# W_o, residual, norm and transposes of the first eight row tiles placed between the score groups of the long dense heads

## The chip, the cores and the metric

One Trainium2 chip, eight cores, one program on all of them. Each core takes one batch row's alternate 128-row blocks: 2048 of the 4096 positions, 16 row tiles of 128. There is no exchange between cores. The metric is the device time of the slowest core in microseconds (us), the median of several executions.

On a core, TensorE (PE), ScalarE (ACT), VectorE (DVE), GpSimd (POOL) and SyncE (SP) run their own instruction streams in order; each instruction may wait on semaphores, and whatever stands behind a waiting instruction on the same engine waits with it.

## What is computed

One decoder layer. The part that matters here:

```python
out_a = dilated_attention(qa, ka, va, rel_bias)      # 8 heads
out_b = causal_block_attention(qb, kb, vb)           # 8 dense causal heads
mixed = concat([out_a, out_b], -1)                   # 1024 wide
h = h + einsum('bse,ed->bsd', mixed, w_o)
hn = rms_norm(h, norm_ffn_g)
hid = square(relu(einsum('bsd,df->bsf', hn, w_ff1)))
h = h + einsum('bsf,fd->bsd', hid, w_ff2)
```

A row's W_o product needs all 16 heads of that row, and the norm needs the whole row of the sum. The first 1024 rows of a core attend only to the first half of the keys.

## The kernel before

The work runs in stages: projections; then attention in the order given by `tiles`: eight short dense heads (first 1024 rows, M = 0), the dilated heads in far and near tiles, eight long dense heads (last 1024 rows, M = 1); then W_o with residual and norm (`order_ffn`, steps `wo`, `hx`, `htr`), then the two FFN products (`up`, `dn`). One list of steps, written by `order_attention` and `order_ffn` with the class `Order`, fixes the order on every engine: each engine walks the list and takes the steps that are its own. `O.later(n, ...)` puts a step n turns behind; one turn is one score group.

A **score group** k of a long dense head is one block of 128 keys against 1024 queries. In turn k the list holds: scores S of group k+2 (PE, L884, up to two matmuls of 512 columns into a pair of PSUM banks), the exponential E of group k (ACT, L1113, up to 128x1024, out of that pair), the mask of a diagonal block (DVE, L1331), and the value product PV of group k-3 (PE, L925, up to eight matmuls of 65 columns, into pair 2). A long head has 32 groups: 18 of full width (1024 queries), then two each of 896, 768, 640, 512, 384, 256 and 128 queries; eight heads make 256 groups. At a head's end DVE divides by the denominators (L1346, L1348), and after every second head PE turns the result around (`tq`, eight transposes, L935) and DVE copies it (`tc`, L1355).

The dense heads' scores rotate over three pairs of banks:

```python
SPA = (0, 1)
SPB = (0, 1, 3)
```

With three pairs S of group k+2 waits for E of group k-1; the dilated heads use two pairs (SPA), where S of group k+2 waits for E of group k. Both waits are `pair_ready` in `pe_a`.

After the last head, for each of the 16 row tiles: two times eight matmuls of 512 columns (L954) into banks 0 to 3, DVE adds the residual (L1389), ACT takes the sum of squares in one Square with accumulation (L1127), then Ln and Exp of a 128x1 column (L1129, L1131), POOL scales the row to bf16 (L1573), PE transposes it three tiles later (eight transposes, L965), and DVE multiplies by the norm's gain into `hnT` (L1400). SP stores the sum (`h1_d`) and loads the next residual rows. POOL issues three of the eight W2 loads between the tiles, and the other five after them. Then the FFN runs, PE-bound, to the end.

Of the kernel before, what the change touches and what calls it, by code (L numbers as in the profile page):

```python
# [17 lines left out]
EPS = 1e-6  # L18
# [281 lines left out]


def order_attention(O, tiles, lag):

# [14 lines left out]

    def turn_back(end):
        t = O.nth("tq")  # L320
        p = 3 if end else SPB[turns["b"] % len(SPB)]
# [4 lines left out]
        O.later(1 if end else 2, lambda: O.add("tc", t, p))  # L326

    def score(k):
# [12 lines left out]
        out_of[k] = p  # L341
        O.add("S", kind, k, load, M, h, unit, first, p, ready)

    def value(k):
        kind, load, M, h, f, unit, first, last = groups[k]
        if first:
            p = 2 if kind == "b" else 3 - f % 2
            free_for[f] = (p, last_use.get(p))
            last_use[p] = ("q", 2 * fi[f] + 2) if kind == "b" else ("o", fi[f] + 1)
        p, ready = free_for[f]  # L350
        if kind != "f" or last:
            O.add("PV", kind, k, load, M, h, f, unit, first, last, p, ready)
        if kind == "b" and (last or unit[0] == lo_last[M]):
            O.add("oq", fi[f], int(last), k, p)
        if last and kind == "b":
            end = k == len(groups) - 1
            if h % 2:
                O.later(1 if end else 3, lambda: turn_back(end))
        elif last and kind == "f":
            O.add("of", fi[f], k, p, M)  # L360
        elif last:
            d = O.nth("d")
            O.add("oc", fi[f], k, p, M, d)
            O.later(7, lambda: O.add("rc", d))
            O.later(10, lambda: O.add("rb", d))
            O.later(14, lambda: O.add("fm", d, M, h))

    score(0)
# [12 lines left out]

# [37 lines left out]
def order_ffn(O):  # L419
    for i in range(16 + 3):  # L420
        if i < 16:
            for half in range(2):
                b, u = O.ring("wo", PB)
                O.add("wo", i, half, b, u)
            O.add("hx", i)
        if i >= 3:
            b, u = O.ring("T", TB)
            O.add("htr", i - 3, b, u)
        O.turn()
        if i in (5, 9, 13):  # L430
            O.add("w2", i // 4 - 1)
    for g in range(3, 8):
# [13 lines left out]
def build_program():  # L446
# [52 lines left out]
    with contextlib.ExitStack() as es:  # L499
# [15 lines left out]
        rb_in, oh_in, eb_done = sem("rb_in"), sem("oh_in"), sem("eb_done")  # L515
        ust_out, tt_dve, tt_act = [sem(f"ust_out{i}") for i in range(2)], sem("tt_dve"), sem("tt_act")
        prep, trig_done, tab_done = sem("prep"), sem("trig_done"), sem("tab_done")
# [115 lines left out]
        for i in range(2):  # L633
# [9 lines left out]
        KVh = [dict(K=KV[i % 2]["K"][:, 2048 * (i // 2):2048 * (i // 2 + 1)], V=KV[i % 2]["V"][:, 16 * (i // 2):16 * (i // 2 + 1), :],  # L643
                    Q=KV[i]["Q"] if i < 2 else Qx[i - 2]) for i in range(4)]
        pb3 = [r3(A.b16(1024), 512) for _ in range(6)]
        osb = [A.f32(1024, parts=65) for _ in range(NOSB)]
        obq3 = [r3(A.b16(1024), 128) for _ in range(2)]
# [29 lines left out]
        late = W2b3[:, 4:16, :].rearrange("p a b -> p (a b)").bitcast(F32)  # L677
        wt = [late[:, i * 1024:(i + 1) * 1024] for i in range(6)]
        A.top = base
        hid3 = r3(A.b16(32 * 512), 512)  # L680
# [143 lines left out]
        def pair_ready(q, ready):  # L824

            if ready:
                q.wait_ge({"e": e_done, "o": oc_done, "q": oq_done, "t": tq_done}[ready[0]], ready[1])

# [3 lines left out]
        def pe_a(q, e):  # L832
# [4 lines left out]
            for t in plan_a:  # L837
# [91 lines left out]
                elif k == "tq":  # L929
# [4 lines left out]
                    for i in range(8):  # L934
                        mm = e.transpose(pst[:, i * 128:(i + 1) * 128], obq3[t % 2][:, i, :], ident)  # L935
                    mm.then_inc(tq_full, 1)
                else:
                    pe_c(q, e, t)

        def w2_rows(f):  # L940
            return W2a3[:, f, :] if f < 8 else W2b3[:, f - 8, :] if f < 24 else W2c3[:, f - 24, :]

        def pe_c(q, e, t):
            k = t[0]
            if k == "wo":
                _, i, half, b, u = t
                q.wait_ge(e_done, n_groups)
                q.wait_ge(fm_done, 2 * n_div)
                q.wait_ge(tq_done, 8 if i >= 8 else 4)
                q.wait_ge(wo_in, 32)  # L950
                q.wait_ge(free[b], u)
                for f in range(8):
# [3 lines left out]
                mm.then_inc(full[b], 1)  # L956
            elif k == "htr":
                _, i, b, u = t
                q.wait_ge(oc_done, n_out)
                q.wait_ge(oq_done, 32)  # L960
                q.wait_ge(hs_done, i + 1)
                q.wait_ge(free[b], u)
                pst = ps[b].bitcast(BF16)
                for kk in range(8):
                    mm = e.transpose(pst[:, kk * 128:(kk + 1) * 128], xs_c[i % 2][:, kk * 128:(kk + 1) * 128], ident)  # L965
                mm.then_inc(full[b], 1)
# [151 lines left out]
        def act_c(q, e, t):  # L1118
            if t[0] == "hx":
                i = t[1]  # L1120
# [261 lines left out]
        def dve_c(q, e, t):  # L1382
            k = t[0]
            if k == "wo":
                _, i, half, b, u = t
                q.wait_ge(full[b], u + 1)
# [3 lines left out]
            elif k == "htr":  # L1390
                _, i, b, u = t
                c, j = i // 4, i % 4
                q.wait_ge(full[b], u + 1)
                q.wait_ge(pv_done, n_groups)
                if c >= 2:
                    q.wait_ge(fm_done, 2 * n_div)
                    q.wait_ge(den_in[(n_div - 1) % 2], 16 * ((n_div + 1) // 2))
                    q.wait_ge(tq_full, 8)
# [126 lines left out]
        def gp_a(q, e):  # L1525
            pieces = finished = 0
            stage_1_over(q)
            for t in plan_a:
# [14 lines left out]
                elif t[0] == "w":  # L1543
                    g = t[1]
                    q.wait_ge(pv_done, pair_end[3] + 1)
                    if g < 2:
                        cs = slice(g * 512, (g + 1) * 512)
                        e.dma_start(out=Wo3[:, :, cs], in_=w_o[:, cs].rearrange("(k p) c -> p k c", p=128)).then_inc(wo_in, 16)
# [5 lines left out]
        def gp_c(q, e, t):  # L1554
            if t[0] == "w2":
                g = t[1]
                q.wait_ge(pv_done, n_groups)
                if g >= 2:
                    q.wait_ge(fm_done, 2 * n_div)
                if g >= 3:  # L1560
                    for i in range(6):
# [6 lines left out]
                e.dma_start(out=dst, in_=w_ff2[g * 512:(g + 1) * 512, :].rearrange("(f p) c -> p f c", p=128)).then_inc(w2_in[g], 16)  # L1568
            elif t[0] == "hx":
                i = t[1]  # L1570
                q.wait_ge(h_rs, i + 1)
                q.wait_ge(fm_done, 2 * n_div)
                e.tensor_scalar(out=xs_c[i % 2], in0=wt[i % 6], scalar1=small[:, 4 * (i % 2) + 2:4 * (i % 2) + 3],  # L1573
                                scalar2=1.0, op0=ALU.mult, op1=ALU.mult).then_inc(hs_done, 1)
# [158 lines left out]
        def sp_c(q, e, t):  # L1733
            k = t[0]
            if k in ("lx", "hx"):
                i = t[1] if k == "hx" else None
                for v in range(6) if k == "lx" else (i + 4,):
# [62 lines left out]
        far_out = n_out  # L1800
        wo_bank = {t[1:3]: t[3:5] for t in plan_a if t[0] == "wo"}
        htr_bank = {t[1]: t[2:4] for t in plan_a if t[0] == "htr"}
# [137 lines left out]
```

## Time and profile before

| | |
|---|---|
| time, three executions | 1425.64, 1427.16 (median), 1431.77 us |
| profiled execution, its own time | 1425.9 us |
| its span, slowest core (core 4) | 1424.3 us; the others 1413.5 to 1418.9 |
| busy on core 4 | PE 1227.8, ACT 737.2, DVE 492.5, POOL 244.8 us |
| long dense heads | about 697 to 908 us of the span |
| W_o, residual, norm, transposes | about 908.7 to 975.8 us |
| FFN | 975.8 us to the end |

An engine's busy time over the whole span is an average over stages that have different limits, so the table only says where to look: the change touches the stretch from 697 to 976 us, and the rows below are taken there. A row's duration on ACT reaches from its start to its end, and neighbouring rows on ACT overlap a little, so the distance of starts is the cost of one. The same holds for the matmuls.

### The profile page before, as it was taken

The page shows a single profiled execution, that of the slowest core. Times are in us where ns is not written, and L with a number is a line of the kernel's source. Part 1 is how long each engine was busy: PE and PEld are TensorE (multiplying, and loading weights), DVE is VectorE, ACT ScalarE, POOL GpSimd, SP SyncE. Part 2 cuts the span into 40 slices and gives each one's busy share as a digit, 9 for nine tenths or more (in the row PEclk, how much of TensorE's full clock was granted, in tenths as well). Part 3 has the DMA queues.
Part 4 walks back from the last instruction along what each step waited for, and adds up shares of the span by engine and source line. Part 5 has one row for each costly group of instructions (what it writes and reads, how often), then busy time and mean ns, then how long its engine had stood idle before and what let it go on. Part 6 is the DMA issues. An engine that isn't in the chain of part 4 may idle for free.

```text
span 1424.3 us, 26200 instructions; the slowest of 8 cores (1413.5 to 1424.3 us)
## 1 busy us (share of the span) xinstructions
PE 1227.8 (86%) x8730; PEld 638.2 (45%) x8888; DVE 492.5 (35%) x916; ACT 737.2 (52%) x1341; POOL 244.8 (17%) x294
## 2 busy tenths in 40 slices
PE   2878888888987767999787787898999999999998
PEld 1344444444443444444454554454444444444443
DVE  6535445445543333442111111364312411411420
ACT  3545645655555977777799999533301301310310
POOL 4152151151160301254220000032000000000000
PEclk9998999999998999999999999999999999999999
DMA  9973973864669840343699314289611011002001
GB/s 196 175 116 87 153 102 96 156 94 109 75 82 158 255 94 24 106 137 105 133 147 178 86 44 132 88 231 232 101 60 60 0 45 74 1 30 89 1 30 59
DMA packets 106755, 147.54 MB, mean 104 GB/s; under 512 B 35389, under 2 KB 79421, under 8 KB 105856
## 3 DMA queue, kind: packets, MB, share of 16 engines
q1 hardware_dynamic: 77296, 104.90, 32.9%
q0 software_dynamic: 29328, 40.96, 16.3%
q8 instruction: 75, 1.23, 0.4%
q14 instruction: 56, 0.46, 0.1%
HBM read 126.00 MB, written 45.89 MB: 121 GB/s over the span
## 4 chain that ended last, share of the span: by engine, by line
PE 67%; ACT 14%; issue 7%; DVE 4%; SPq 3%; DMA 2%; POOL 1%; ACTq 0%; DVEq 0%; another core or an unknown queue 0%; POOLq 0%
PE pp L974 16%; PE pp L984 15%; ACT arena L1113 9%; PE pp L884 5%; PE pp L954 4%; PE pp L735 4%; PE pp L721 4%; PE pp L897 3%; PE pp L743 3%; PE pp L857 2%; PE pp L807 2%; PE pp L862 2%; PE pp L925 2%; PE pp L702 1%; PE pp L710 1%
## 5 line engine op out<-in xcount | busy, mean ns | idle before, releaser
L1113 ACT ACTIVATE arena<-pp,arena 128x1024 bf16<-128x1024 f32 (+7 forms) x384 | 294.3, 924 | 22.1 <-PE pp L884 14.6
L1139 ACT ACTIVATE arena<-pp 128x512 f32<-128x512 f32 x128 | 76.4, 597 | 316.1 <-PE pp L974 314.4
L974 PE MATMUL pp<-arena 128*128 128x512 bf16 x1003 | 223.1, 382 | 1.1
L984 PE MATMUL pp<-arena 128*128 128x512 bf16 x1004 | 220.6, 379 | 1.1
L884 PE MATMUL pp<-arena 128*128 128x512 bf16 (+3 forms) x587 | 170.9, 355 | 53.8 <-ACT arena L1113 37.9
L974 PEld LDWEIGHTS pp<-arena 128*128 128x128 bf16 x1024 | 100.8, 98 | 122.5 <-issue 3.3
L984 PEld LDWEIGHTS pp<-arena 128*128 128x128 bf16 x1024 | 100.2, 98 | 120.8
L925 PE MATMUL pp<-arena 128*128 128x65 bf16 x2176 | 132.7, 196 | 19.1 <-DVE arena L1370 6.3
L925 PEld LDWEIGHTS pp<-arena 128*128 128x128 bf16 x2176 | 114.6, 99 | 73.1 <-issue 23.4
L1411 DVE TENSOR_TENSOR arena<-arena 128x512 bf16<-128x512 f32 x128 | 88.7, 693 | 137.3 <-ACT arena L1139 137.3
L721 PE MATMUL pp<-arena 128*128 128x512 bf16 x368 | 92.5, 395 | 13.6 <-DVE arena L1243 6.3
L1331 DVE TENSOR_TENSOR arena<-arena 128x128 bf16<-128x128 bf16 x128 | 31.6, 250 | 204.2 <-ACT arena L1113 204.0
L1104 ACT ACTIVATE arena<-pp 128x1024 bf16<-128x1024 f32 (+2 forms) x80 | 78.1, 981 | 25.4 <-PE pp L862 14.4
L1418 DVE TENSOR_TENSOR arena<-pp,arena 128x512 f32<-128x512 f32 x32 | 22.1, 692 | 195.9 <-PE pp L984 195.9
L884 PEld LDWEIGHTS pp<-arena 128*128 128x128 bf16 x640 | 46.6, 98 | 88.0 <-issue 82.1
L1445 POOL TENSOR_SCALAR arena<-arena 128x1024 bf16<-128x1024 f32 x32 | 36.4, 1138 | 186.7 <-ACT arena L1016 186.7
L1224 DVE SCALAR_TENSOR_TENSOR arena<-pp,arena 128x512 bf16<-128x512 f32 x48 | 35.9, 747 | 82.7 <-ACT arena L1031 82.7
L721 PEld LDWEIGHTS pp<-arena 128*128 128x128 bf16 x384 | 37.9, 101 | 58.9 <-issue 22.5
L735 PE MATMUL pp<-arena 128*128 128x512 bf16 x244 | 62.7, 404 | 1.1 <-issue 0.7
L1573 POOL TENSOR_SCALAR arena<-arena 128x1024 bf16<-128x1024 f32 x16 | 17.9, 1120 | 231.5 <-ACT arena L1131 231.5
L954 PE MATMUL pp<-arena 128*128 128x512 bf16 x248 | 56.8, 379 | 0.4
L1512 POOL TENSOR_TENSOR arena<-arena 64x512 bf16<-64x512 f32 x32 | 40.6, 1270 | 75.3 <-DMA arena<-rd_d 72.9
(159 smaller groups left out, 1470.1 us busy)
## 6 DMA issues: line engine op xcount, KB each, us to landing
arena<-xr SPq DMA_DIRECT2D x48, 512.0 KB, 9.2
arena<-w_ff POOLq DMA_DIRECT2D x16, 1024.0 KB, 26.2
h_d<-arena SPq DMA_DIRECT2D x16, 512.0 KB, 8.9
arena<-h_d SPq DMA_DIRECT2D x16, 512.0 KB, 3.6
out<-arena SPq DMA_DIRECT2D x16, 512.0 KB, 2.6
vf_d<-arena SPq DMA_DIRECT2D x128, 32.5 KB
va_d<-arena SPq DMA_DIRECT2D x8, 520.0 KB
vb_d<-arena SPq DMA_DIRECT2D x8, 520.0 KB, 15.8
```

Source lines behind the costliest of these rows:

```text
L721: mm = e.matmul(ps[b], lhsT=W[:, kk, ft * 128:(ft + 1) * 128], rhs=xnT3[s % 2][:, kk, :], start=(kk == 0), stop=(kk == 7))
L735: mm = e.matmul(ps[b], lhsT=xnT3[s % 2][:, kk, j * 128:(j + 1) * 128], rhs=Wva3[:, kk, :], start=(kk == 0), stop=(kk == 7))
L743: mm = e.matmul(ps[b], lhsT=Wcq3[:, kk, ft * 128:(ft + 1) * 128], rhs=xnT3[0][:, kk, :], start=(kk == 0), stop=(kk == 7))
L884: mm = e.matmul(pairs[p][:, lo * 128:hi * 128], lhsT=P["K"][:, n * 128:(n + 1) * 128], rhs=P["Q"][:, lo * 128:hi * 128], start=True, stop= ...
L925: mm = e.matmul(ot[:, i * 128:i * 128 + 65], lhsT=pf[:, i * 128:(i + 1) * 128], rhs=head_buf(load)["V"][:, n, :], start=first and i % 4 == ...
L954: mm = e.matmul(ps[b], lhsT=mixed, rhs=Wo3[:, f, half * 512:(half + 1) * 512], start=(f == 0), stop=(f == 7))
L974: mm = e.matmul(ps[b], lhsT=W13[:, kk, f * 128:(f + 1) * 128], rhs=hnT4[:, c, kk, :], start=(kk == 0), stop=(kk == 7))
L984: mm = e.matmul(ps[b], lhsT=hid3[:, f, j * 128:(j + 1) * 128], rhs=w2_rows(f)[:, half * 512:(half + 1) * 512], start=(f == 0), stop=(f == 31))
L1104: e.activation(out=pb3[g % 6][:, :, cols], in_=r3(pairs[p], 512)[:, :, cols], func=AF.Exp, scale=SCALE_A).then_inc(e_done, 1)
L1113: e.activation(out=pf[:, i0 * 128:1024], in_=pairs[p][:, i0 * 128:1024], func=AF.Exp, scale=rkB3[:, n, h:h + 1]).then_inc(e_done, 1)
L1139: e.activation(out=rl[n % 2], in_=ps[b], func=AF.Relu).then_inc(free[b], 1)
L1411: e.tensor_tensor(out=hid3[:, f, :], in0=rl[n % 2], in1=rl[n % 2], op=ALU.mult).then_inc(hid_done, 1)
```

## The change

The first eight row tiles (`EARLY`) leave the stage behind the last head. Tile i begins 36 + 26 i groups into the long heads and is dealt out over 26 turns: in turns 0 to 15 one W_o matmul each (`wm`: eight for bank 6, eight for bank 7, that is, for pair 3), behind the PV of the turn; the residual add (`we`) behind the eighth and the sixteenth; then, still in turn 15, `hy`: DVE squares the sum (a 128x1024 product in f32) and reduces it to a column; two turns later Ln (`hl`), three turns later Exp (`hr`) on ACT; POOL scales, SP stores; in turn 24 PE transposes into bank 6 (`htr`) and DVE writes `hnT`. A turn-back that falls due comes in turn 18. Pair 3 is therefore taken from the scores: the long heads use SPA, two pairs. The residual loads are issued before the second long head instead of the last. W_o comes in both halves ahead of the first W1 load, and POOL's other seven W1 loads now stand in line with the eight `hy` scalings. The stage behind the last head has eight tiles left; 28 of its matmuls (seven of eight for four banks) stand ahead of the last turn-back, and its three W2 loads come behind tiles 9, 11 and 13. A few buffers change places (score copies, `osb`), so that `hnT` of the first tiles has room.

```diff
+EARLY = 8
+EARLY_AT, EARLY_STEP = 36, 26
...
+    def mixed_rows(i, at):
+        half, f = at // 8, at % 8
+        if f == 0:
+            b = 6 + half
...
+        O.add("wm", i, half, f, b, u, ready_of[i, half])
+        if f == 7:
+            O.add("we", i, half, b, u)
+            if half:
+                O.add("hy", i)
+                O.later(2, lambda: O.add("hl", i))
+                O.later(3, lambda: O.add("hr", i))
+
+    def rows_back(i):
+        u = O.use(6)
+        O.add("htr", i, 6, u, last_use.get(3))
+        last_use[3] = ("w", u + 1)
...
-        banks = SPB if kind == "b" else SPA
+        banks = SPB if kind == "b" and not M else SPA
...
+        i, at = divmod(k - second - EARLY_AT, EARLY_STEP)
+        if k < len(groups) and 0 <= i < EARLY:
+            if at < 16:
+                mixed_rows(i, at)
+            elif at == 18 and (k - second - lag) // 64 > turned - 4:
+                turn_back(False, 1)
+                turned += 1
+            elif at == 24:
+                rows_back(i)
...
-bring(("b", 15, 1), ("lx",))
+bring(("b", 9, 1), ("lx",))
...
 def order_ffn(O):
-    for i in range(16 + 3):
+    begun = {}
+    for i in range(EARLY, EARLY + 2):
+        for half in range(2):
+            begun[i, half] = O.ring("wo", PB)
+            O.add("wo", i, half, *begun[i, half], 0, 7)
+    O.settle()
+    for i in range(EARLY, 16 + 3):
...
         def act_c(q, e, t):
+            if t[0] == "hl":
+                i = t[1]
+                q.wait_ge(h_ss, i + 1)
+                q.wait_ge(hs_done, i - 1)
+                ss, ln = (small[:, 4 * (i % 2) + v:4 * (i % 2) + v + 1] for v in range(2))
+                e.activation(out=ln, in_=ss, func=AF.Ln, scale=1.0 / 1024.0, bias=EPS).then_inc(h_ln, 1)
...
         def dve_c(q, e, t):
+            if k == "hy":
...
+                e.tensor_tensor(out=hsq, in0=wt[i % 6], in1=wt[i % 6], op=ALU.mult).then_inc(h_sq, 1)
+                q.wait_ge(h_sq, i + 1)
+                e.tensor_reduce(out=small[:, 4 * (i % 2):4 * (i % 2) + 1], in_=hsq, axis=AXX, op=ALU.add).then_inc(h_ss, 1)
```

**PE, four groups into the second long head.** Names: pp0, pp1, pp3 are the score pairs, pp2 the pair of the values; L884 becomes L943 (scores), L925 becomes L984 (values), L1005 is the new W_o matmul. Before:

```order
L884 MATMUL pp0<-arena 128x512 x2
L925 MATMUL pp2<-arena 128x65
L884 MATMUL pp1<-arena 128x512 x2
L925 MATMUL pp2<-arena 128x65 x8
L884 MATMUL pp3<-arena 128x512 x2
L925 MATMUL pp2<-arena 128x65 x8
```

Now, at the same place:

```order
L943 MATMUL pp0<-arena 128x512 x2
L984 MATMUL pp2<-arena 128x65 x8
L1005 MATMUL pp3<-arena 128x512
L943 MATMUL pp1<-arena 128x512 x2
L984 MATMUL pp2<-arena 128x65 x8
L1005 MATMUL pp3<-arena 128x512
```

The scores alternate between two pairs, and each turn of a tile ends with one W_o matmul, which the next scores stand behind.

**DVE, the second long head.** L1422 is the mask (L1331 before), L1490 the residual add, L1482 and L1484 the square and its reduction. Before:

```order
L1331 TENSOR_TENSOR arena<-arena 128x128 [waits e_done] x6
L1346 RECIPROCAL arena<-pp 128x4 [waits pv_done,oq_done]
L1348 TENSOR_TENSOR arena<-pp,arena 128x4x64 [waits rr_done]
L1331 TENSOR_TENSOR arena<-arena 128x128 [waits e_done] x2
L1346 RECIPROCAL arena<-pp 128x4 [waits pv_done,oq_done]
```

Now, behind that reciprocal and its product:

```order
L1490 TENSOR_TENSOR arena<-pp,arena 128x512 [waits full6,hx_in0]
L1422 TENSOR_TENSOR arena<-arena 128x128 [waits e_done] x2
L1490 TENSOR_TENSOR arena<-pp,arena 128x512 [waits full7]
L1482 TENSOR_TENSOR arena<-arena 128x1024 [waits free6,free7,fm_done]
L1484 TENSOR_REDUCE arena<-arena 128x1 [waits h_sq]
L1422 TENSOR_TENSOR arena<-arena 128x128 [waits e_done] x4
```

The second add, the square and the reduction stand one behind the other, ahead of the next masks.

**ACT, the diagonal groups of the second long head.** L1113 becomes L1193 (exponential), L1204 and L1209 are Ln and Exp of a tile's norm. Before:

```order
L1113 ACTIVATE arena<-pp,arena 128x1024 [waits s_full,pv_done] x18
L1113 ACTIVATE arena<-pp,arena 128x896 [waits s_full,pv_done] x2
L1113 ACTIVATE arena<-pp,arena 128x768 [waits s_full,pv_done] x2
L1113 ACTIVATE arena<-pp,arena 128x640 [waits s_full,pv_done] x2
L1113 ACTIVATE arena<-pp,arena 128x512 [waits s_full,pv_done] x2
```

Now:

```order
L1193 ACTIVATE arena<-pp,arena 128x896 [waits s_full,pv_done] x2
L1193 ACTIVATE arena<-pp,arena 128x768 [waits s_full,pv_done]
L1204 ACTIVATE arena<-arena 128x1 [waits h_ss]
L1193 ACTIVATE arena<-pp,arena 128x768 [waits s_full,pv_done]
L1209 ACTIVATE arena<-arena 128x1 [waits h_ln]
L1193 ACTIVATE arena<-pp,arena 128x640 [waits s_full,pv_done] x2
```

The last matmul of the first tile stands in the turn of the second exponential of 896; Ln comes behind one further exponential, Exp behind two, and the later exponentials stand behind both.

## Rows read from the trace of the kernel before

**Rows 1.** Stretches, core 4: two long heads; stretch, length, busy (count) by engine, clock, DMA.

```profile
725.00:751.80 26.80, 21.65 (x258) 13.51 (x259) 2.92 (x12) 26.43 (x34) 0.00 (x0) 1.00 1.15 184
858.50:885.20 26.70, 21.36 (x263) 13.71 (x264) 3.61 (x13) 26.33 (x34) 0.00 (x0) 1.00 0.53 175
```

**Rows 2.** Timeline, last long head: start, length, engine, instructions, idle before. Full-width groups.

```profile
891.14 1.19 ACT L1113 ACTIVATE arena<-pp,arena 128x1024 bf16<-128x1024 f32 x1
892.47 0.59 PE L884 MATMUL pp<-arena 128*128 128x512 bf16 x2 [0.17 <-ACT arena L1113]
893.48 0.59 PE L884 MATMUL pp<-arena 128*128 128x512 bf16 x2 [0.17 <-ACT arena L1113]
```

**Rows 3.** Timeline, PE, first long head, while PE caught up.

```profile
701.39 0.59 PE L884 MATMUL pp<-arena 128*128 128x512 bf16 x2
701.83 0.40 PE L925 MATMUL pp<-arena 128*128 128x65 bf16 x8
702.07 0.59 PE L884 MATMUL pp<-arena 128*128 128x512 bf16 x2
```

**Rows 4.** Timeline, PE, W_o stage: begin, a tile's transposes and the next's, first FFN matmuls.

```profile
908.68 13.76 PE L954 MATMUL pp<-arena 128*128 128x512 bf16 x62
926.18 0.61 PE L965 MATMUL pp<-arena 128*128 128x128 bf16 x8
930.08 0.61 PE L965 MATMUL pp<-arena 128*128 128x128 bf16 x8
975.84 9.37 PE L974 MATMUL pp<-arena 128*128 128x512 bf16 x30
```

**Rows 5.** Timeline, PE and DVE, W_o stage: a tile's matmuls, its second add.

```profile
922.73 3.62 PE L954 MATMUL pp<-arena 128*128 128x512 bf16 x16
926.45 0.69 DVE L1389 TENSOR_TENSOR arena<-pp,arena 128x512 f32<-128x512 f32 x1 [0.97 <-PE pp L954]
```

**Rows 6.** Groups by line, whole span: engine, shapes, count, busy, mean ns, idle before.

```profile
L1400 DVE TENSOR_TENSOR arena<-pp,arena 128x1024 bf16<-128x1024 bf16 x16 | 19.4, 1216 | 1.1 <-PE pp L965 1.1
L1283 DVE TENSOR_REDUCE arena<-arena 128x8 f32<-128x768 f32 x16 | 15.1, 941 | 0.0
L1178 DVE TENSOR_TENSOR arena<-arena 128x512 f32<-128x512 f32 x2 | 1.4, 682 | 0.0
L1129 ACT ACTIVATE arena<-arena 128x1 f32<-128x1 f32 x16 | 3.2, 203 | 1.5
```

**Rows 7.** Timeline, first long head's begin, PE and ACT.

```profile
697.83 1.04 PE L884 MATMUL pp<-arena 128*128 128x512 bf16 x2
699.03 1.11 ACT L1113 ACTIVATE arena<-pp,arena 128x1024 bf16<-128x1024 f32 x1 [6.07 <-PE pp L884]
699.12 1.04 PE L884 MATMUL pp<-arena 128*128 128x512 bf16 x2
```

**Rows 8.** Timeline, ACT and PE, last head: narrow groups, first and last.

```profile
898.12 1.14 ACT L1113 ACTIVATE arena<-pp,arena 128x896 bf16<-128x896 f32 x1
905.73 0.48 ACT L1113 ACTIVATE arena<-pp,arena 128x128 bf16<-128x128 f32 x1
...
897.50 0.54 PE L884 MATMUL pp<-arena 128*128 128x384 bf16 x2 [0.23 <-ACT arena L1113]
905.36 0.22 PE L884 MATMUL pp<-arena 128*128 128x128 bf16 x1
```

**Rows 9.** Timeline and stretches, first short dense heads: an idle PE, the clock behind it.

```profile
523.17 0.54 PE L884 MATMUL pp<-arena 128*128 128x384 bf16 x2 [0.39 <-ACT arena L1113]
527.04 0.21 PE L925 MATMUL pp<-arena 128*128 128x65 bf16 x1 [3.33 <-DVE arena L1331]
...
527.00:529.00 2.00, 1.84 (x10) 1.01 (x10) 0.70 (x4) 0.88 (x2) 0.00 (x0) 0.50 0.29 82
529.00:531.00 2.00, 1.78 (x24) 1.50 (x25) 0.29 (x2) 1.53 (x3) 0.00 (x0) 0.66 0.13 30
```

**Rows 10.** Timeline, DVE, end of the W_o stage: an add that waits for residual rows.

```profile
966.47 1.29 DVE L1389 TENSOR_TENSOR arena<-pp,arena 128x512 f32<-128x512 f32 x2 [3.09 <-DMA arena<-xr]
```

More of the change, by code:

```diff
@@ L317, in order_attention, with turn_back @@
             fi[f] = O.nth("fb" if kind == "b" else "fa")
-    def turn_back(end):
+    def turn_back(end, M):
         t = O.nth("tq")
+        if M:
+            O.add("tq", t, 3, last_use.get(3))
+            last_use[3] = ("t", t + 1)
+            O.later(1 if end else 2, lambda: O.add("tc", t, 3))
+            return
         p = 3 if end else SPB[turns["b"] % len(SPB)]
@@ L356, in value @@
             end = k == len(groups) - 1
-            if h % 2:
-                O.later(1 if end else 3, lambda: turn_back(end))
+            if h % 2 and not M:
+                O.later(3, lambda: turn_back(False, 0))
+            elif end:
+                O.later(2, lambda: turn_back(True, 1))
         elif last and kind == "f":
@@ L366, in value @@
             O.later(14, lambda: O.add("fm", d, M, h))
+    second = next(k for k in range(len(groups)) if groups[k][0] == "b" and groups[k][2])
+    turned = 4
     score(0)
@@ L644, in build_program @@
                     Q=KV[i]["Q"] if i < 2 else Qx[i - 2]) for i in range(4)]
+        osb = [A.f32(1024, parts=65) for _ in range(NOSB)]
         pb3 = [r3(A.b16(1024), 512) for _ in range(6)]
-        osb = [A.f32(1024, parts=65) for _ in range(NOSB)]
         obq3 = [r3(A.b16(1024), 128) for _ in range(2)]
@@ L678, in build_program @@
         wt = [late[:, i * 1024:(i + 1) * 1024] for i in range(6)]
+        xs_e = [W2b3[:, i, :] for i in range(2)]
+        hsq = W2b3[:, 2:4, :].rearrange("p a b -> p (a b)").bitcast(F32)
         A.top = base
@@ L936, in pe_a @@
                     mm.then_inc(tq_full, 1)
+                elif k == "wm":
+                    _, i, half, f, b, u, ready = t
+                    if f == 0:
+                        q.wait_ge(fm_done, 2 * (n_div - 2))
+                        q.wait_ge(tq_done, 4)
+                        q.wait_ge(wo_in, 32)
+                        q.wait_ge(free[b], u)
+                        pair_ready(q, ready)
+                    mixed = (mixA3 if f < 4 else mixB3)[:, f % 4, i * 128:(i + 1) * 128]
+                    mm = e.matmul(ps[b], lhsT=mixed, rhs=Wo3[:, f, half * 512:(half + 1) * 512],
+                                  start=(f == 0), stop=(f == 7))
+                    if f == 7:
+                        mm.then_inc(full[b], 1)
                 else:
@@ L945, in pe_c @@
             if k == "wo":
-                _, i, half, b, u = t
+                _, i, half, b, u, f0, f1 = t
                 q.wait_ge(e_done, n_groups)
                 q.wait_ge(fm_done, 2 * n_div)
-                q.wait_ge(tq_done, 8 if i >= 8 else 4)
+                q.wait_ge(tq_done, 8 if f1 == 8 else 7)
                 q.wait_ge(wo_in, 32)
-                q.wait_ge(free[b], u)
-                for f in range(8):
+                if f0 == 0:
+                    q.wait_ge(free[b], u)
+                for f in range(f0, f1):
                     mixed = (mixA3 if f < 4 else mixB3)[:, f % 4, i * 128:(i + 1) * 128]
@@ L955, in pe_c @@
                                   start=(f == 0), stop=(f == 7))
-                mm.then_inc(full[b], 1)
+                if f1 == 8:
+                    mm.then_inc(full[b], 1)
             elif k == "htr":
-                _, i, b, u = t
-                q.wait_ge(oc_done, n_out)
-                q.wait_ge(oq_done, 32)
+                _, i, b, u, ready = t
+                if i < EARLY:
+                    pair_ready(q, ready)
+                else:
+                    q.wait_ge(oc_done, n_out)
+                    q.wait_ge(oq_done, 32)
                 q.wait_ge(hs_done, i + 1)
@@ L1118, in act_c @@
         def act_c(q, e, t):
-            if t[0] == "hx":
+            if t[0] == "hl":
[4 more added lines that the diff above has]
+                e.activation(out=ln, in_=ss, func=AF.Ln, scale=1.0 / 1024.0, bias=EPS).then_inc(h_ln, 1)
+            elif t[0] == "hr":
+                i = t[1]
+                q.wait_ge(h_ln, i + 1)
+                ln, rs = (small[:, 4 * (i % 2) + v:4 * (i % 2) + v + 1] for v in (1, 2))
+                e.activation(out=rs, in_=ln, func=AF.Exp, scale=-0.5).then_inc(h_rs, 1)
+            elif t[0] == "hx":
                 i = t[1]
@@ L1545, in gp_a @@
                     q.wait_ge(pv_done, pair_end[3] + 1)
-                    if g < 2:
-                        cs = slice(g * 512, (g + 1) * 512)
+                    for half in range(2 if g == 0 else 0):
+                        cs = slice(half * 512, (half + 1) * 512)
                         e.dma_start(out=Wo3[:, :, cs], in_=w_o[:, cs].rearrange("(k p) c -> p k c", p=128)).then_inc(wo_in, 16)
```

61 lines of the change are left out of this document (41 added, 20 removed).

## Prediction

> **What bounds the kernel now.** I read the stretches of the long dense heads first [rows 1]. In a head of 26.7 us ACT is busy for 26.3 to 26.4, PE for 21.4 to 21.7, at a granted clock of 1.00, the higher of its two levels (2.4 GHz): ACT, which does the exponentials, is the limit, and PE has about 5 us to spare in each head. The timeline of PE shows the same from the other side: before each full-width score PE waits 0.17 us for an exponential, and scores start 1.01 us apart [rows 2]. Where PE is not held up, a score and its value product take 702.07 - 701.39 = 0.68 us [rows 3]. So each full-width group leaves PE 1.01 - 0.68 = 0.33 us, and one more matmul of 512 columns fits.
>
> Then the W_o stage [rows 4]. It lasts from 908.68 to 975.84, 67.2 us, and there PE is the limit: from one tile's transposes to the next's are 930.08 - 926.18 = 3.90 us. The idea of the change can be read from these two stages: move work of the PE-bound stage into PE's gaps in the ACT-bound one. What decides is what it puts on ACT's path.
>
> **Gain.** Eight tiles leave the W_o stage in its steady state: 8 x 3.90 = **-31.2 us**. Its start and its end (the last norm, some 6 us) stay, since eight tiles still run through it. The 28 matmuls ahead of the last turn-back only change places: PE then waits for that turn-back's copy behind them instead of before them. The turn-backs' own work is unchanged.
>
> **Cost 1: ACT waits for the norm.** The order on ACT is E(k), E(k+1), Ln, E(k+2), Exp, where k is the turn of a tile's sixteenth matmul. With two pairs the score in front of that matmul waits for E(k). Counted from the end of E(k): the score starts 0.14 later (an exponential of 891.14 + 1.19 = 892.33 releases a score at 892.47 [rows 2]); score and value product take 0.68; the matmul's record ends about 0.38 after that (a score of two is 0.59, its second starts 0.21 in); DVE starts 0.10 after the last matmul (922.73 + 3.62 = 926.35, then 926.45 [rows 5]). That is 1.30. The add takes 0.69 [rows 5]. The square of 1024 f32 values is not in the trace; 512 take 0.68 and 1024 of another type 1.22 [rows 6], and I take 1.22. The reduction takes 0.94 for 768 [rows 6]; with the same slope of 0.53 us for 512 elements it is 1.21 for 1024. With three hops of 0.10 the column is there, and Ln can start, at 1.30 + 0.69 + 1.22 + 1.21 + 0.30 = 4.72. E(k+1) has ended at about 1.01. So ACT stands idle for 3.7 us at each Ln, and behind it stands every later exponential. In narrow groups both ends move earlier by nearly as much. PE cannot hide it: of the next scores two are ready, and nothing more is allowed. Add 0.20 each for Ln and Exp [rows 6] and 0.1 for each break in ACT's overlap (an exponential after a pause takes 1.11 [rows 7], the distance in a run is 1.01): 8 x (3.7 + 0.4 + 0.2) = **+34.4**. Ends: the wait is 2.7 if PE's matmul and the hops cost nothing, and 4.3 if a mask and a division of DVE come between, so 26 to 39.
>
> **Cost 2: two pairs instead of three.** A pair's round is score, hop to ACT, exponential, hop back: 0.59 [rows 2] + 0.16 (697.83 + 1.04 = 698.87 to 699.03 [rows 7]) + 1.11 [rows 7] + 0.14 = 2.00 for two groups, against 2 x 1.01 on ACT. Full-width groups just come out even; nothing is left for a delay. In narrow groups the exponential shrinks faster than the hops: the 14 of a head take ACT 898.12 to 905.73 and one more, about 7.85 us [rows 8], a mean of 0.56. Their rounds are 0.14 + 0.16 + 0.11 plus score plus distance; the scores of the seven widths fall about evenly from 0.54 to 0.22 [rows 8], mean 0.38. So 7 x (0.41 + 0.38 + 0.56) = 9.45 us per head, 1.6 more. Of this some 0.7 is idle time that ACT has at a head's change already (26.7 - 18 x 1.01 - 7.85), and which the slower rounds absorb: 8 x 0.9 = **+7** (0 to 13).
>
> **Cost 3: PE's clock behind the wait.** In each wait PE stands still until the exponential behind Ln has ended: 3.7 + 0.2 + 1.11, less what it still had to do, about 4.2 us. An idle time of 3.33 us was followed by a granted clock of 0.50, the lower level (1.2 GHz), from 527.0 to about 530.3 (the mean of 0.66 in the second stretch puts its end there) [rows 9]. At that level score and value product take 699.12 - 697.83 = 1.29 us [rows 7] against 1.01: about three groups, 0.8 us per tile, **+6.4** (0 to 8).
>
> **Cost 4: PE's and pair 3's small delays.** The eight transposes of a tile (their distance is under 0.45 of the 0.61 in rows 4) overrun a slot's 0.33 by 0.1 to 0.3. In four tiles the next W_o matmul comes two narrow turns behind them and waits about 0.5 for DVE's 1.22 us of gain [rows 6]: **+3** (0 to 6). The W_o matmuls themselves, 0.22 in a gap of 0.33, cost nothing, by this cover alone; if the clock is low they are not covered. SP's loads and stores and POOL's scalings are off the path: residuals are asked for before the second long head begins, and W1's last piece before the last head ends, while the FFN begins with the first.
>
> **Cost 5: the shorter stage's end.** An add already waited 3.09 us there for residual rows [rows 10]; now three W2 loads fall into its 36 us: **+1** (-2 to +4).
>
> Sum: -31.2 + 34.4 + 7 + 6.4 + 3 + 1 = +20.6 us. The profiled execution took 1425.9, the median is 1.3 above it: 1427.2 + 20.6 = **1448 us**, slower.
>
> **A rule weighed.** In the rows, PE pauses 0.17 us before every score while the clock stays at 1.00 [rows 1, 2]. The Trainium skill, TensorE: Matmul & The Clock Gate, section A second HAM failure mode: psum-queue depth-cycling, says that cycling through PSUM banks makes PE pause between groups of matmuls so often that its clock swings between the two levels. By the rows the pauses alone cost nothing here; by that rule the whole stretch would, and the sum would go to about 1480.
>
> **Rivals.** (a) *The wait is there, the clock stays up*, because PE's pauses come out shorter than counted. For it: at an idle time of 4.2 us I am extrapolating from few places. Against: 3.33 us was enough [rows 9]. 1448 - 6.4 = 1441. (b) *Faster*: ACT never waits at Ln, because something else holds it back (scores, masks) until the column is ready. Then costs 1 and 3 shrink to the small ACT work, 8 x 0.6 = 5: -31.2 + 5 + 7 + 3 + 1 = -15, 1412. It decides at a wait of about 2.0 us per tile, where gain and costs cancel (without the fallen clock). Against it: the score ahead of the sixteenth matmul is itself held by E(k), so PE cannot run ahead. (c) *The clock swings over the whole stretch*: half of the 256 groups at 1.29 instead of 1.01, 128 x 0.28 = 36 less the 6 already counted, about 1478. Against it: rows 1. The rule above is its ground. (d) *The W_o stage doesn't give back what left it*, because loads and stores bound its last tiles: some 9 us more, 1457. For it: rows 10. Against: eight of its sixteen residual loads are gone.
>
> **Chances.** Forecast 0.62, (a) 0.18, (b) 0.08, (c) 0.04, (d) 0.08. The range takes the forecast with its bounds (they don't all fall on one side), (a) and (d), and leaves (b) and (c) out: 1430 to 1461. Half a per cent, 7.1 us, is about what a measurement of this kernel can tell from no change: under 1420 counts as faster, over 1434 as slower. (b) gives faster 0.07; the low ends of (a) and of the forecast and the high end of (b) give 0.11 for the same; 0.82 is left for slower.
>
> **What would show it.** In the changed kernel's profile: eight idle times of 3 to 4.5 us on ACT ahead of L1204, put down to DVE L1484; PE idle for about 4 us eight times, and a clock of 0.5 for some 3 us behind each; long heads that take about 50 us more in all; narrow groups 0.9 us slower per head also where no tile's norm falls; a W_o stage of about 36 us. The forecast is wrong if ACT's idle time ahead of L1204 is under 2 us, or if the W_o stage stays above 45 us.

## The result, and the profile after

The changed kernel is slower: the time after over the time before is **1.0196 (95% interval 1.0168 to 1.0224)**, which on 1427.2 us is 28 us more, 1451 to 1459. The profiled execution took 1453.88 us, and the forecast was 1448. Some executions on the chip were disturbed and are left out of every ratio.

The page of the changed kernel begins with the span and the busy times; the span of the slowest core was 1424.3 us before.

```profile
span 1452.0 us, 26388 instructions; the slowest of 8 cores (1442.3 to 1452.0 us)
...
PE 1247.0 (86%) x8888; PEld 636.8 (44%) x8888; DVE 513.6 (35%) x932; ACT 736.0 (51%) x1325; POOL 244.3 (17%) x294
```

The busy time of ACT is what it was (737.2 us before), so the loss is waiting. Two lengths tell where, and they carry the rest of this text. **L** runs from the first to the last of the 64 masks of the long heads, and so spans seven heads and a head's narrow part. **T** runs from the last mask to the first matmul of the FFN. Here is the masks' line as the view by source line gives it (count, durations in ns, first and last start), first before, then after.

```profile
L1331 DVE TENSOR_TENSOR arena<-arena x64: 224/226/473, 710.7 to 906.3; 128x128 bf16<-128x128 bf16 x64
```

```profile
L1422 DVE TENSOR_TENSOR arena<-arena x64: 210/225/1100, 711.6 to 964.8; 128x128 bf16<-128x128 bf16 x64
```

L went from 906.3 - 710.7 = 195.6 us to 253.2. On the other cores it is 195.4 to 195.6 before and 251.9 to 253.2 after: a length that hardly depends on the core. The end of T is in the timeline of PE, which answers to [rows 4]: the stage's first matmuls, two tiles' transposes, and the first matmuls of the FFN.

```profile
965.55 6.20 PE L1030 MATMUL pp<-arena 128*128 128x512 bf16 x28
...
985.34 0.61 PE L1045 MATMUL pp<-arena 128*128 128x128 bf16 x8
...
989.24 0.61 PE L1045 MATMUL pp<-arena 128*128 128x128 bf16 x8
...
1003.62 8.63 PE L1054 MATMUL pp<-arena 128*128 128x512 bf16 x28
```

The distance of two tiles is 3.90 us as before, there are eight fewer, and T went from 975.84 - 906.3 = 69.5 to 1003.62 - 964.8 = 38.8 us. So L gave +57.6, T gave -30.7, the part ahead of the first mask +0.9, and the FFN nothing: together the 27.7 us between the spans.

The groups of ACT in the long heads show the largest piece of L (columns as in [rows 6]).

```profile
L1204 ACT ACTIVATE arena<-arena 128x1 f32<-128x1 f32 x8 | 1.6, 204 | 31.4 <-DVE arena L1484 31.4
L1209 ACT ACTIVATE arena<-arena 128x1 f32<-128x1 f32 x8 | 1.6, 194 | 0.0
```

Eight idle times ahead of Ln, 31.4 us in all, 3.9 each, put down to the reduction. The last of them in the timelines of PE, DVE and ACT:

```profile
943.42 0.69 DVE L1490 TENSOR_TENSOR arena<-pp,arena 128x512 f32<-128x512 f32 x1 [6.80 <-PE pp L1005]
944.35 1.23 DVE L1482 TENSOR_TENSOR arena<-arena 128x1024 f32<-128x1024 f32 x1 [0.24 <-DVE arena L1490]
945.68 1.22 DVE L1484 TENSOR_REDUCE arena<-arena 128x1 f32<-128x1024 f32 x1
...
947.05 0.20 ACT L1204 ACTIVATE arena<-arena 128x1 f32<-128x1 f32 x1 [3.93 <-DVE arena L1484]
947.19 1.12 ACT L1193 ACTIVATE arena<-pp,arena 128x1024 bf16<-128x1024 f32 x1
...
948.45 1.01 PE L943 MATMUL pp<-arena 128*128 128x512 bf16 x2 [4.35 <-ACT arena L1193]
949.26 0.64 PE L984 MATMUL pp<-arena 128*128 128x65 bf16 x8
949.72 1.04 PE L943 MATMUL pp<-arena 128*128 128x512 bf16 x2
```

Read downwards: ACT is idle from 943.12, then come the add, the square and the reduction one after the other, the Ln 0.15 us behind them, then the exponential that stood behind Ln in ACT's order, and 1.26 us after its start the score that needed its banks. PE had been idle for 4.35 us, and its matmuls now take longer: a score and its value product come 949.72 - 948.45 = 1.27 us apart. The stretches around it, and the whole of L, show the granted clock (the figure behind the five engines):

```profile
944.00:948.40 4.40, 0.10 (x4) 0.00 (x0) 2.56 (x3) 1.35 (x4) 0.00 (x0) 0.85 0.68 238
948.40:953.30 4.90, 4.85 (x35) 2.64 (x36) 0.00 (x0) 4.06 (x5) 1.11 (x1) 0.50 0.02 5
...
711.60:964.80 253.20, 200.28 (x2117) 117.75 (x2118) 67.69 (x137) 204.00 (x254) 20.03 (x19) 0.91 0.52 114
```

The clock is at its lower level (0.50, 1.2 GHz) for all of the 4.9 us behind this idle time. PE's idle times at the eight waits are 4.28 to 4.51 us on this core (up to 4.73 on the others), and the clock fell at each of them; over L it is 0.91 in the mean on this core (0.91 or 0.92 on the others), and over the same stretch before it was 1.00.

### The profile page after: what moved, and what is told of

Same layout as the page of the kernel before. It is cut to its first block, busy times and chain, and to the rows that moved or that the text cites. A ratio compares the mean times of both kernels' runs of the same rounds, so it can differ in the third digit from the quotient of the medians.

```text
span 1452.0 us, 26388 instructions; the slowest of 8 cores (1442.3 to 1452.0 us)
## 1 busy us (share of the span) xinstructions
PE 1247.0 (86%) x8888; PEld 636.8 (44%) x8888; DVE 513.6 (35%) x932; ACT 736.0 (51%) x1325; POOL 244.3 (17%) x294
## 4 chain that ended last, share of the span: by engine, by line
PE 71%; ACT 11%; DVE 7%; issue 6%; DMA 2%; SPq 2%; another core or an unknown queue 0%; POOL 0%; DVEq 0%; ACTq 0%; POOLq 0%
PE pp L1054 15%; PE pp L1064 15%; PE pp L943 8%; ACT arena L1193 5%; PE pp L794 4%; PE pp L780 4%; PE pp L984 3%; PE pp L956 3%; PE pp L802 3%; PE pp L916 2%; PE pp L1030 2%; PE pp L921 2%; PE pp L866 2%; PE pp L1005 2%; ACT arena L1107 1%
## 5 line engine op out<-in xcount | busy, mean ns | idle before, releaser
L1193 ACT ACTIVATE arena<-pp,arena 128x1024 bf16<-128x1024 f32 (+7 forms) x384 | 303.5, 875 | 36.1 <-PE pp L943 19.9
L943 PE MATMUL pp<-arena 128*128 128x512 bf16 (+3 forms) x640 | 191.8, 370 | 69.3 <-ACT arena L1193 58.3
L1054 PE MATMUL pp<-arena 128*128 128x512 bf16 x1024 | 224.1, 382 | 0.0
L1064 PE MATMUL pp<-arena 128*128 128x512 bf16 x1024 | 221.7, 379 | 0.0
L1054 PEld LDWEIGHTS pp<-arena 128*128 128x128 bf16 x1024 | 100.8, 98 | 122.4 <-issue 3.2
L984 PEld LDWEIGHTS pp<-arena 128*128 128x128 bf16 x2176 | 119.1, 101 | 79.7 <-issue 33.4
L1064 PEld LDWEIGHTS pp<-arena 128*128 128x128 bf16 x1024 | 100.2, 98 | 120.8
L984 PE MATMUL pp<-arena 128*128 128x65 bf16 x2176 | 136.9, 199 | 15.4 <-DVE arena L1461 7.0
L780 PE MATMUL pp<-arena 128*128 128x512 bf16 x384 | 95.5, 397 | 15.2 <-DMA arena<-w_in 6.9
L943 PEld LDWEIGHTS pp<-arena 128*128 128x128 bf16 x640 | 47.9, 99 | 118.4 <-issue 109.2
L1422 DVE TENSOR_TENSOR arena<-arena 128x128 bf16<-128x128 bf16 x128 | 33.9, 269 | 132.4 <-ACT arena L1193 132.2
L794 PE MATMUL pp<-arena 128*128 128x512 bf16 x256 | 67.6, 418 | 0.0
L780 PEld LDWEIGHTS pp<-arena 128*128 128x128 bf16 x384 | 38.0, 101 | 62.6 <-issue 26.8
L1307 DVE TENSOR_TENSOR arena<-pp,arena 128x1024 bf16<-128x1024 bf16 x32 | 38.8, 1219 | 34.2 <-PE pp L761 33.9
```

Of the source, the lines that this page charges most:

```text
L780: mm = e.matmul(ps[b], lhsT=W[:, kk, ft * 128:(ft + 1) * 128], rhs=xnT3[s % 2][:, kk, :], start=(kk == 0), stop=(kk == 7))
L794: mm = e.matmul(ps[b], lhsT=xnT3[s % 2][:, kk, j * 128:(j + 1) * 128], rhs=Wva3[:, kk, :], start=(kk == 0), stop=(kk == 7))
L943: mm = e.matmul(pairs[p][:, lo * 128:hi * 128], lhsT=P["K"][:, n * 128:(n + 1) * 128], rhs=P["Q"][:, lo * 128:hi * 128], start=True, stop= ...
L984: mm = e.matmul(ot[:, i * 128:i * 128 + 65], lhsT=pf[:, i * 128:(i + 1) * 128], rhs=head_buf(load)["V"][:, n, :], start=first and i % 4 == ...
L1054: mm = e.matmul(ps[b], lhsT=W13[:, kk, f * 128:(f + 1) * 128], rhs=hnT4[:, c, kk, :], start=(kk == 0), stop=(kk == 7))
L1064: mm = e.matmul(ps[b], lhsT=hid3[:, f, j * 128:(j + 1) * 128], rhs=w2_rows(f)[:, half * 512:(half + 1) * 512], start=(f == 0), stop=(f == 31))
```

## The experiments

Theory A, as it stood before the first run: of the 58 us, 31.4 are the wait for the norm, some 10 the two pairs, some 10 the low clock behind the waits, and the rest Ln, Exp, broken overlap and pair 3. Its rivals: the two pairs are the main loss, or the wait only covers other waits. Where a ratio's interval is wide, L and T decide. T stayed at 38.7 to 39.0 us in every kernel that moves eight tiles, on every core.

### Two pairs alone

The kernel before, without any moved tile:

```diff
-        banks = SPB if kind == "b" else SPA
+        banks = SPB if kind == "b" and not M else SPA
```

The turn-backs of the long heads go to pair 3, as in the change.

> The kernel before, with the long dense heads' scores in two pairs of banks and their turn-backs in the third; no tile is moved. Theory A (the long heads lose about 58 us in the change: 31.4 in ACT's idle times ahead of Ln, about 10 in the two pairs, about 10 in the low clock behind each idle time, the rest in Ln, Exp, broken overlap and pair 3): the first long head of the change, which holds no tile, is 1.3 us longer than before, so 8 x 1.3 = 10 us slower than the kernel before: about 1438 (1433 to 1442). Theory B (the third pair carried the long heads, and two pairs are the main loss): 20 us or more slower, 1447 or above. Theory C (the third pair was idle ballast): no change, 1427 +/- 3.

Ratio 1.0109 (0.9958 to 1.0261), too wide to tell. L is 207.9 to 208.3 us on the eight cores: **+12.5**. That is near theory A's 10, and far from 20 or from none. The timeline of ACT on core 0 shows the beginnings of three heads:

```profile
717.34 6.14 ACT L1118 ACTIVATE arena<-pp,arena 128x1024 bf16<-128x1024 f32 x6 [0.37 <-PE pp L930]
...
745.87 17.30 ACT L1118 ACTIVATE arena<-pp,arena 128x1024 bf16<-128x1024 f32 x17 [0.52 <-PE pp L930]
...
774.36 25.81 ACT L1118 ACTIVATE arena<-pp,arena 128x1024 bf16<-128x1024 f32 x28 [0.36 <-PE pp L930]
```

A head takes 774.36 - 745.87 = 28.5 us against the 26.7 of [rows 1]: 1.8 more. Full-width groups keep their distance (17.30 us for 17). The loss lies in the narrow groups, and the idle time at a head's change, 0.36 to 0.52 here, is as it was (0.37 to 0.42 before).

The clock is the other thing to read here, in one stretch of the same core:

```profile
706.00:914.00 208.00, 162.74 (x1928) 101.07 (x1926) 26.35 (x96) 198.91 (x238) 12.06 (x12) 1.00 0.52 102
```

It stays at 1.00, though the scores cycle through two pairs and PE pauses before most of them: 163 waits for an exponential in this core's L, 43.0 us in all (125 and 26.8 us on the same core in the kernel before). The Trainium skill, TensorE: Matmul & The Clock Gate, section A second HAM failure mode: psum-queue depth-cycling, has the clock swinging between its levels under such cycling; this trace does not agree.

### Ln later in ACT's order

```diff
-                O.later(2, lambda: O.add("hl", i))
-                O.later(3, lambda: O.add("hr", i))
+                O.later(6, lambda: O.add("hl", i))
+                O.later(7, lambda: O.add("hr", i))
```

> The change with Ln four turns later in ACT's order (six turns behind a tile's sixteenth matmul instead of two) and Exp one turn behind it. Theory A: Ln finds its column ready in full-width turns (4 x 1.01 us more, against idle times of 3.9) and almost ready in narrow ones; the 31 us of idle time ahead of Ln fall below 6, the low clock behind them goes too, and the time falls by 35 to 42 us to 1415 to 1422, below the kernel before. Theory B (the two pairs are the main loss; removing the wait only uncovers PE's and pair 3's waits): 1435 to 1445. Theory C (the wait moves to the transposes of the tile, whose norm now comes four turns later): ACT's idle time appears behind L1045 and the time stays above 1445.

Ratio to the kernel before 0.9995 (0.9957 to 1.0033), 1427 us instead of 1455: the wait for the norm was worth about 28 us, less than theory A's 35 to 42. L is 220.3 to 221.5, some 32 us shorter than in the change. The waits of PE and of ACT on core 1 (who waited for whom, us in all, times, longest) say why it isn't 41:

```profile
PE pp L984 <- DVE arena L1422: 5.0, 4, 1.9
PE pp L984 <- DVE arena L1439: 2.5, 1, 2.5
PE pp L1005 <- DVE arena L1501: 2.0, 4, 0.8
...
ACT arena L1204 <- DVE arena L1484: 3.3, 4, 1.4
```

In the change PE's waits for DVE in L are 1.9 us in all. Now value products wait for masks (5.0) that stand behind the square and the reduction in DVE's order, and for a division (2.5), and four Ln still wait. So theory A named the wait rightly and overrated its removal: in the change DVE has these masks done by the time PE goes on, since everything else stands still meanwhile.

The low clock did not go either, though theory A had it go. Here are the wait for the division in the timeline of PE, then the whole of L and the stretch behind that wait, on the same core:

```profile
812.87 0.38 PE L984 MATMUL pp<-arena 128*128 128x65 bf16 x4 [2.46 <-DVE arena L1439]
...
706.60:927.00 220.40, 191.61 (x2112) 112.21 (x2112) 66.75 (x137) 201.74 (x254) 20.03 (x19) 0.97 0.55 129
...
812.50:815.80 3.30, 2.93 (x24) 2.10 (x25) 0.52 (x2) 1.21 (x2) 0.00 (x0) 0.50 0.96 229
```

Over L the clock is 0.96 or 0.97 on every core, not 1.00. That the waits for DVE, the four Ln and the low clock that is left make up the 9 us that are missing fits these rows, but none of them was tried by itself.

A second version puts Ln eight turns behind, Exp nine, the transposes at the tile's turn 26, and the tiles 27 turns apart (four numbers of the code).

> As the run before, with Ln eight turns behind the sixteenth matmul, Exp nine, the tile's transposes two turns later (turn 26 of the tile) and a step of 27 turns between tiles instead of 26. Theory A: no idle time ahead of Ln is left in narrow turns either; 2 to 6 us faster than the run before, 1411 to 1418. Theory C (the next tile's first matmul now comes directly behind the transposes and waits 1.2 us for VectorE's gain, in every tile): no faster than the run before, 1 to 8 us slower.

Ratio 0.9948 (0.9903 to 0.9993). No idle time is left ahead of Ln, but L is 220.2 to 221.8, the same as with six turns, and the two ratios' intervals overlap. The waits of PE on core 1:

```profile
PE pp L1005 <- DVE arena L1501: 6.6, 7, 1.2
PE pp L984 <- DVE arena L1422: 4.5, 3, 1.8
```

A tile's first matmul now stands right behind the previous tile's transposes and waits for their gain, seven times up to 1.2 us. Theory C had this wait: what Ln gave, pair 3 took. The clock over L is 0.98 or 0.99.

### The clock by itself

Matmuls whose product nobody reads keep PE busy during the wait, in the bank that the tile's first half has left:

```diff
             if at < 16:
                 mixed_rows(i, at)
+            elif at == 16:
+                O.add("fill", i, 16)
```

> As the run before (Ln eight turns late) with sixteen matmuls of 512 columns added in the turn behind each tile's sixteenth matmul, whose product is never read: 16 x 0.22 = 3.5 us of PE work per tile in a place where nothing waits any more. Theory A: they hold the next scores up by 3.5 us less PE's slack (about 0.3 per group for the groups that are ready), so 8 x 2 to 8 x 3.2 = 16 to 26 us slower than the run before, with a clock that stays at 1.00. Theory B (PE has room for them): under 8 us slower.

The kernel that ran was the change itself with this addition, Ln two turns behind the matmul; the expectation was written for the version with the late Ln, and its numbers don't apply. On the change it measures something better, the wait without the fallen clock. ACT's idle time ahead of Ln is 31.4 us as in the change. On core 0, one filling and the score behind it, in the timeline of PE, and then two stretches:

```profile
789.22 3.62 PE L1016 MATMUL pp<-arena 128*128 128x512 bf16 x16
793.73 0.59 PE L945 MATMUL pp<-arena 128*128 128x512 bf16 x2 [0.90 <-ACT arena L1202]
794.16 0.41 PE L986 MATMUL pp<-arena 128*128 128x65 bf16 x8
```

```profile
789.00:794.00 5.00, 4.11 (x27) 1.87 (x26) 2.84 (x3) 1.67 (x4) 0.08 (x1) 1.00 1.00 364
702.00:946.00 244.00, 214.62 (x2255) 121.95 (x2253) 68.36 (x137) 201.91 (x255) 20.03 (x19) 1.00 0.58 119
```

Over L the clock stays at 1.00 on seven cores (0.99 on core 6, whose L is the 244.6), and L is 243.5 to 244.6 (243.7 the median): **9.3 us** less than the change's median of 253.0, by 128 useless matmuls. The ratio to the kernel before is 1.014 (1.004 to 1.024).

With eight instead of sixteen, the idle times of PE are 2.55 to 2.78 us:

> The change itself, wait ahead of Ln and all, with eight matmuls of 512 columns whose product is never read in the turn behind each tile's sixteenth matmul: PE's idle times of about 4.4 us become about 2.7. Theory A (the clock falls because PE stands idle, and the low clock costs L 9.3 us, as sixteen such matmuls show, with which L was 243.7 at a granted clock of 1.00): ACT's idle time ahead of Ln stays at 31.4; with half the filling L comes out between 243 and 248 and the granted clock between 0.96 and 1.00. Theory B (the filling with sixteen gained L its 9.3 us in another way than by the clock, by order of work): the clock is as with sixteen, and L differs by 3.5 us or more from it. Theory C (eight are not enough, the clock falls as without): L about 253, clock 0.91.

L is 247.3 to 250.9, and here it differs from core to core; ratio 1.0158 (1.0127 to 1.0189). Theory A's ranges begin it and do not hold it: the gain is 2 to 6 of the 9.3 us, and the clock over L is 0.95 to 0.97 instead of 0.96 to 1.00. The same wait in the timeline of PE on core 3, and then on core 5:

```profile
765.31 0.59 PE L945 MATMUL pp<-arena 128*128 128x512 bf16 x2 [2.78 <-ACT arena L1202]
```

```profile
774.21 0.96 PE L945 MATMUL pp<-arena 128*128 128x512 bf16 x2 [2.78 <-ACT arena L1202]
```

After the same idle time the score takes 0.59 us on one core and 0.96 on the other. On core 3 the clock fell behind three of the eight idle times, on core 5 behind seven, and L is 247.3 and 250.9. Over the eight cores the two go together: where the clock over L is 0.97, L is 247.3 to 247.7; at 0.96 it is 248.7 to 249.2; at 0.95 it is 249.9 and 250.9. That is some 1.4 us for each 0.01; carried on to 1.00, it makes L about 243, an estimate from these three steps, and with sixteen it was 243.7. (Carried down to the change's 0.91 it would make 256, where 253 was measured, so the steps are not even.) The order of work is the same on all eight cores: that the clock makes L longer, and that this is what the filling took away, is thereby shown.

### One tile per head

From here on a version that keeps the gain. Seven tiles, each in the sixteen full-width turns of a long head; in the narrow groups scores use three pairs again; Ln six turns behind; the square per half, the reduction two turns behind it; the transposes in two halves of four, in full-width turns of the next head.

```diff
-        banks = SPB if kind == "b" and not M else SPA
-        p = banks[turns[kind] % len(banks)]
...
+        j = (k - second) % 32
+        if kind == "b" and M:
+            p = SPA[j % 2] if j < WIDE else SPB[(j - WIDE) % 3]
...
-        i, at = divmod(k - second - EARLY_AT, EARLY_STEP)
...
+        i, at = divmod(k - second - 32, 32)
+        if 0 <= i < EARLY and at < 16:
+            mixed_rows(i, at)
+        if 1 <= i <= EARLY and at == 1:
+            rows_back(i - 1)
```

EARLY is 7 and WIDE 20.

> Seven tiles instead of eight, one in each long head from the second on, their sixteen matmuls in the head's first sixteen turns (full-width groups); from a head's twentieth group on its scores go through three pairs again; Ln six turns behind the last matmul; the tile's transposes and the turn-back's in two halves of four, in the full-width turns of the next head; the square done per half. Two lengths are read, each the same within 0.6 us on all cores of a run so far: L, from the first to the last mask of the long heads (195.6 before, about 253 in the change, 208.1 with two pairs alone, 220 to 222 with the late Ln), and T, from there to the first matmul of the FFN (69.4 before, 38.9 in the change). Theory A (the wait for the norm, the clock behind it, the two pairs in narrow groups and DVE's waits are all of the cost; W_o matmuls in full-width turns are free): L = 197 to 203, T = 69.4 - 7 x 3.9 = 42 to 43, so the time is 1427 - 27 + 2 to 7 = 1402 to 1408. Theory B (W_o matmuls cost PE time beside two pairs in full-width turns too, as two pairs come out just even there): L = 206 or more, 1411 or above.

1404.8 us (1406.4 over all executions), ratio **0.9875 (0.9838 to 0.9911)**. T is 42.9 to 43.5, L 203.4 to 203.8: just over theory A's 203, and below theory B's 206; the clock over L is 1.00 on every core. Of the parts of this edit only the third pair was tried by itself, below. Of PE's waits for DVE one is left, in three places (core 3):

```profile
PE pp L1022 <- DVE arena L1465: 4.8, 3, 1.6
```

That is a tile's ninth matmul, in the bank whose turn-back DVE copies behind the tile's add and square.

With WIDE at 32 the narrow groups go back to two pairs:

> As the run before, but the long heads' scores stay in two pairs in narrow groups too. Theory A (the cost of two pairs measured alone, 12.5 us, lies in the narrow groups and adds to the rest): L is 11 to 14 us above the run before. Theory B (with the tiles out of the narrow groups two pairs are enough there): L within 4 us of it.

L is 213.0 to 213.3, **9.5 us** more; ratio 0.9931 (0.9911 to 0.995). This is a little under theory A's 11 to 14, for a reason that no run shows, and well over theory B's 4: the third pair is needed in the narrow groups.

Last, the copy one turn earlier:

```diff
-                O.later(1 if end else 2, lambda: O.add("tc", t, 3))
+                O.later(1, lambda: O.add("tc", t, 3))
```

> As one tile per head with three pairs in narrow groups, with the copy of each turn-back one turn earlier in VectorE's order, ahead of the tile's first add and square instead of behind them. There PE waited 4.8 us in three places for that copy. Theory A (these waits are what is left on the path): L falls from 203.6 by 4 to 5 us to 198.5 to 200, T stays at 43, the time is 1406.4 - 4.5 = 1402 (1399 to 1405). Theory B (the copy's place is taken by another wait, for the exponentials): L above 202.

L is 198.7 to 199.2, T 42.9 to 43.5, both as theory A had it. **1399.2 us, ratio 0.9798 (0.9755 to 0.984)**: faster than both kernels. The waits of ACT in L, on core 3, are down to eight for a value product; the kernel before has seven of these at the heads' changes (2.7 us on this core):

```profile
ACT arena L1212 <- PE pp L999: 3.0, 8, 0.6
```

## Why the prediction was right, and where its sizes were off

The sign, the mechanism and the range held; the sum came out 7 us short of the ratio's 28. By its own steps:

**Gain.** Forecast -31.2 and +1 for the stage's end: -30.2. T measured -30.7. The rival in which the W_o stage doesn't give back is out.

**Cost 1, the wait for the norm.** Forecast 3.7 us per tile, measured 3.9, put down to the reduction as foretold; the square took 1.225 us and the reduction 1.220 where 1.22 and 1.21 were estimated. The 0.2 lie in the three hops: 0.30 was taken for them, and the last wait's rows above have 0.24, 0.10 and 0.15. With Ln, Exp and the broken overlap it was to be 34.4. Moving Ln away brought the change level with the kernel before. The rival in which ACT never waits at Ln is out.

**Cost 2, two pairs.** The term that was mis-sized most: +7 forecast (0 to 13), +12.5 measured alone. Full-width groups came out even, as forecast, and the 1.6 us more per head in the narrow groups are near what was measured: 1.8 for one head, and 12.5 / 8 = 1.6 over the eight narrow parts that L holds. What failed is the next clause, that some 0.7 us of idle time at a head's change would absorb part of it. That idle time was 0.37 to 0.42 us and stayed, so nothing was absorbed.

**Cost 3, the clock.** +6.4 forecast with an upper bound of 8; 9.3 measured by the filling, over the bound. The clock fell at each wait, as forecast from [rows 9], but the time at the lower level was longer than the 3.3 us read there. L's mean of 0.91 means 2 x 0.09 x 253.2 = 45.6 us at that level, 5.7 us for each wait; it was all of 948.40 to 953.30, and in a narrow part all of this stretch of the changed kernel:

```profile
890.30:897.80 7.50, 6.36 (x55) 4.54 (x56) 2.07 (x7) 5.72 (x11) 1.98 (x2) 0.50 0.36 49
```

One place is too little to size a term that occurs eight times. The rivals in which the clock stays up or swings all through are out, the second by the stretch with two pairs alone. The Trainium skill, TensorE: Matmul & The Clock Gate, section HAM oscillation — how this bites in real kernels, prices such falls at half of the time spent at the lower level. For the 45.6 us that is an estimate of 22.8 by the Trainium skill; here 9.3 were measured, and the measurement decides. Part of the 45.6 us falls into the idle times themselves, where a low clock holds nothing up: the 0.85 over 944.00 to 948.40 is 2 x 0.15 x 4.4 = 1.3 us of it at one wait. Why the rest cost less than half of itself was not separated.

**Cost 4, pair 3 and PE's small delays.** +3 forecast. What is left of L's 57.6 beside 31.4, 12.5 and 9.3, if these three add up, is 4.4, for Ln, Exp, the broken overlap and pair 3 together; the forecast had 8 x 0.6 = 4.8 and 3 for these, 3.4 too much. Part of it is Ln, which was charged with its record of 0.20 us: in the last wait's rows it starts at 947.05 and the exponential behind it at 947.19, so it costs ACT 0.14. And the reason given for PE's share, that W_o matmuls lie in gaps of 0.33 us, does not carry alone. The wait for the norm was a cover too: with Ln late, L is 12 to 14 us above two pairs alone, and the traces show 9 to 11 us of PE's waits for DVE there and a clock of 0.96 to 0.99. How much each of these takes from the path in that version was not separated.

Cost 2 was 5.5 short and Cost 3 was 2.9; Costs 1 and 4 together were 1.6 too high (37.4 against 31.4 + 4.4): the waits came out 1.8 above their 8 x 3.7, the rest 3.4 below. This makes the 6.8 us by which L exceeds the 50.8 that the forecast had for it.

## What to carry to other kernels

When work moves from a stage bound by one engine into another engine's stage, list every instruction it puts on the bound engine and the time at which its operand exists: two ACT instructions of 0.2 us, in order in front of exponentials and four turns early, cost more than the whole stage gained. Price a wait as the wait, the clock behind it and what it covers: here 31.4 and 9.3 us on one side, and waits that only show when it is gone on the other (about 9 us of the 41 did not come back, and part of the low clock stayed). Place such work only where the other engine's slack is (full-width turns), give resources back where it isn't (the third pair in narrow turns), and only then move the late consumer.

## What was unexpected about the hardware

After idle times of PE of the same length (2.55 to 2.78 us), in the same program, the clock fell to its lower level at some places and cores and not at others: at three of eight on one core and seven of eight on another. In the change, at 4.28 to 4.73 us, it fell each time, on every core. With Ln late it also fell at shorter ones: on core 1 at idle times of 2.46, 1.89 and 1.53 us, and once, 1.6 us after PE went on, where the longest was 1.16. With one tile per head idle times of 1.58 to 1.87 us, three on each core, were not followed by a fall. So in these runs the length of the last idle time alone does not tell whether the clock falls. And filling PE with matmuls that compute nothing made the long heads 9.3 us shorter.
